# A buffer of its own, and an earlier load, for the fourth weight quarter of a Strassen-like block in an FFN

**Profiler page.** One profiled execution on the slowest core, in us unless ns is written; L12 is line 12 of the kernel. 1 busy time (PEld: TensorE's weight loads), 2 busy tenths in 40 slices (PEclk: granted clock), 3 DMA queues, 4 the chain that ended last, 5 costly groups with the idle time before them and its releaser, 6 DMA issues.

```text
span 508.6 us, 6554 instructions
## 1 busy us (share of the span) xinstructions
PE 498.1 (98%) x2442; PEld 405.2 (80%) x2442; DVE 380.2 (75%) x491; ACT 296.0 (58%) x375; POOL 102.9 (20%) x191
## 2 busy tenths in 40 slices
PE   8999999999999999999999999999999999999994
PEld 4888887888888888887787887888788888888883
DVE  4899869977666376788986778887697676474765
ACT  5885438645454367777774555636565453443747
POOL 1303220234220202120321010221122333220200
PEclk9999999999999999999999999999999999999998
DMA  7989474998978857859376938854569889748402
GB/s 253 378 264 365 130 221 146 326 335 278 285 245 305 280 186 247 316 160 320 95 230 201 310 134 299 276 184 128 190 214 360 293 286 304 257 141 275 159 5 83
DMA packets 77296, 120.33 MB, mean 237 GB/s; under 512 B 6191, under 2 KB 44761, under 8 KB 77137
## 3 DMA queue, kind: packets, MB, share of 16 engines
q1 hardware_dynamic: 67776, 93.34, 55.8%
q0 software_dynamic: 9184, 26.25, 15.4%
q10 hardware_dynamic: 304, 0.33, 0.2%
HBM read 107.56 MB, written 13.91 MB: 239 GB/s over the span
## 4 chain that ended last, share of the span: by engine, by line
PE 87%; DVE 4%; DMA 4%; ACT 2%; issue 1%; SPq 1%; DVEq 0%; ACTq 0%
PE acc L718 77%; PE turn L718 6%; PE side L718 3%; DMA raw<-in_ffn_w_gu 2%; ACT w_hi L1215 2%; DVE raw L1760 2%; DVE w_lo L1604 2%; DMA h<-in_x 1%; PE turn L758 1%; SPq L570 1%; ACT p L1314 0%; DVE h L2177 0%; DVE gate L2176 0%; SPq L489 0%; ACT res L1580 0%
## 5 line engine op out<-in xcount | busy, mean ns | idle before, releaser
L1604 DVE TENSOR_TENSOR w_lo<-raw,w_hi 128x2048 fp32r<-128x2048 f32 (+1 forms) x90 | 199.5, 2224 | 54.2 <-ACT w_hi L1215 54.1
L1215 ACT ACTIVATE w_hi<-raw 128x2048 fp32r<-128x2048 f32 (+1 forms) x90 | 167.1, 1866 | 88.1 <-PE acc L718 56.4
L718 PE MATMUL acc<-w_hi,hT_hi 128*128 128x512 f32 x432 | 169.9, 394 | 0.7 <-ACT w_hi L1495 0.3
L718 PE MATMUL acc<-w_hi,hT_lo 128*128 128x512 f32 x432 | 168.2, 390 | 0.0
L718 PE MATMUL acc<-w_lo,hT_hi 128*128 128x512 f32 x432 | 168.1, 389 | 0.0
L718 PEld LDWEIGHTS acc<-w_hi,hT_hi 128*128 128x128 f32 x432 | 81.0, 188 | 20.6 <-issue 2.2
L718 PEld LDWEIGHTS acc<-w_hi,hT_lo 128*128 128x128 f32 x432 | 81.1, 188 | 17.1
L718 PEld LDWEIGHTS acc<-w_lo,hT_hi 128*128 128x128 f32 x432 | 81.1, 188 | 16.6 <-DVE w_lo L2098 0.4
L626 POOL DMA_DIRECT2D act_in<-act_dram x92 | 50.1, 551 | 115.4 <-DMA act_dram<-act_sq 97.9
L718 PE MATMUL acc<-w_hi,a_hiT 128*128 128x512 f32 x176 | 68.5, 389 | 0.0
L718 PE MATMUL acc<-w_lo,a_hiT 128*128 128x512 f32 x176 | 68.5, 389 | 0.0
(11 more groups left out here) (253 smaller groups left out, 495.5 us busy)
## 6 DMA issues: line engine op xcount, KB each, us to landing
raw<-in_ffn_w_gu SPq DMA_DIRECT2D x78, 512.0 KB, 5.9
raw<-in_ffn_w_down SPq DMA_DIRECT2D x40, 512.0 KB, 6.3
raw<-in_w_in SPq DMA_DIRECT2D x24, 512.0 KB, 5.4
act_dram<-act_sq POOLq DMA_DIRECT2D x23, 256.0 KB, 5.4
act_in<-act_dram POOLq DMA_DIRECT2D x92, 64.0 KB, 4.4
raw<-in_w_out SPq DMA_DIRECT2D x8, 512.0 KB, 5.2
raw<-in_w_ple_gate SPq DMA_DIRECT2D x8, 512.0 KB, 5.0
raw<-in_ffn_w_gu SPq DMA_DIRECT2D x10, 256.0 KB, 6.3
```

Source lines behind the costliest of these rows:

```text
L718: return nc.tensor.matmul(o, lhsT, rhs, start=start, stop=stop, skip_group_check=True)
L1215: A(hi, raw_of(v), ACT.Copy).then_inc(hi_ready, 1)
L1604: V.tensor_tensor(lo, raw_of(v), hi.bitcast(F32), ALU.subtract).then_inc(lo_ready, 1)
```

**Starting point.**

- median of 3 runs: 509.51 us (509.09 to 510.55)
- profiled execution: time, span: 510.42 us, 508.6 us
- granted clock of TensorE, mean: 0.997
- busy: PE, DVE, ACT: 498.1 (98%), 380.2 (75%), 296.0 (58%) us
- chain that ended last: PE 87%, DVE 4%, DMA 4%, ACT 2%

**Computes.**

```python
def swiglu(x, w_gu, w_down):
    gate, up = jnp.split(x @ w_gu, 2, axis=-1)      # w_gu: 1024 x 5632
    return (jax.nn.silu(gate) * up) @ w_down        # w_down: 2816 x 1024
...
h = h + 0.5 * swiglu(rmsnorm(h, ffn1_norm), ffn1_w_gu, ffn1_w_down)
h = h + hybrid_mixer(rmsnorm(h, mix_norm), ...)
h = h + 0.5 * swiglu(rmsnorm(h, ffn2_norm), ffn2_w_gu, ffn2_w_down)
```

**Patch.** The quarter "21" gets a buffer `raw_s2` of 8 KiB per partition, in the memory of activation chunks 6 to 13. Its load is issued behind the second half of block 4 and ahead of block 5, without a wait, instead of behind block 5 and after s3 has been split. It is done in both FFNs.

```diff
         raw_s = at("raw_s", 14, [P, CH * N])
+        raw_s2 = at("raw_s2", 6, [P, CH * N])
...
             if q == "22":
                 return raw_s[:]
+            if q == "21":
+                return raw_s2[:]
             return raw[:, (U_GU[f] + (3 if q == "11" else 5)) % RING, :]
...
-                return quad(f, ("11", "11", "11", "12", "12", "11", "22")[j])
+                return quad(f, ("11", "11", "11", "12", "21", "11", "22")[j])
...
                 gu_unit(f, 4, 1)
+                gu_quad(f, "21")
                 for kh in range(2):
                     gu_unit(f, 5, kh)
-                sp.wait_ge(lo_ready, U + ITEM["s", 3] + 1)
-                gu_quad(f, "21")
...
-                    out, a, b = quad(f, "11"), quad(f, "12"), quad(f, "11")
+                    out, a, b = quad(f, "11"), quad(f, "21"), quad(f, "11")
```

**Forecast.** The prediction took TensorE, busy for 98% of the span, to bound the kernel; 1.9 us of waits plus 1.1 us of slow restart made 3.0 us, 509.5 to 506.5 us. It predicted 506.6 us, range 505.6 to 508.3.

**Effect.** Change in run time: -0.6%.

| | before | after |
|---|---|---|
| median | 509.89 us (509.00 to 510.55, 6 runs) | 506.89 us (506.49 to 507.09, 6 runs) |
| ratio of after to before, 95% interval | | 0.994 (0.9928 to 0.9953) |
| profiled execution: time, span | 510.42, 508.6 us | 506.87, 505.1 us |

The kernel is 3.0 us faster. The page after: the span, TensorE's busy time, and the chain that ended last by engine.

The account below looks back on a forecast made before the run.

Parts of the forecast that it names:

- The main cause: In front of s4, both FFNs: the late quarter load holds VectorE 4.51 us; loading earlier readies s4's low part 4.5 us sooner.
- TensorE's two waits: In front of s4, once in each FFN: both waits should vanish, saving 1.9 us together.
- slow work behind them: The 12 matmuls of s4 and next 24, both FFNs: slow running after the waits, 1.1 us in both, would go.
- TensorE also restarts slowly after them.: Behind the wait at s4: 12 matmuls take 3.01 and 3.02 for 2.72 us, 24 take 5.71 and 5.72 for 5.44.
- the fallback: For the whole kernel: without the slow restart coming back, only 1.9 us are gained, giving 507.6 us.
- The way to a slower kernel: At block 5's first half: the quarter queued ahead delays it, 3 us exposed per FFN, 512.5 us; slower by over 0.3%: 0.04.

**Why the prediction came true, and the step of it that was wrong.**

**The main cause was read rightly.** The fourth weight quarter was loaded late: its slot came free only when VectorE had made the low part of product s3, one of the seven products of the block algorithm. The load then took about 6 us, and VectorE stood up to 4.5 us for it before it could make the last difference of weight quarters and the low part of product s4, which TensorE needed next. With the quarter in a buffer of its own, loaded without that wait, TensorE's stall in front of s4 is gone in both FFNs, and 509.9 us become 506.9 us. Two runs show that it is the wait. With the new buffer but the load at its old place the kernel took 509.5 us, ratio 0.9997 to before; with the load behind block 5, where it had been, but without the wait, it took 506.7 us, as much as the change itself. A slip of reading that changes nothing: the prediction put the issue of the late load at 70.56 us, where its transfer starts; it was issued at 70.15 us.

The Trainium skill, page Perfetto Trace Analysis, section Optimization Strategy, says to look for the gaps on the engine that one is optimizing, to find what the semaphore there waits for, and to let that dependency start sooner or finish faster. The traces agree: a gap of 1.3 us on TensorE was cured by an earlier issue on SyncE, two engines back, and with the new buffer 5 us earlier were enough (64.51 instead of 69.61 us).

**The sum.** Forecast were 3.0 us, 1.9 us for TensorE's two waits and 1.1 us for slow work behind them; 3.0 us were measured between the medians. Between the two traces the gain of the first FFN is 1.72 us and that of the second 1.28 us, 3.00 us in all. The profiled spans differ by 3.5 us, but 0.55 us of that had arisen ahead of the change's first effect. That the sum came out to a tenth is in part luck, as the stalls differ from one execution to the next: from the last matmul ahead of s4 to the first behind block 5's second half, 37 starts that take 8.39 us in a stream, the profile that the forecast was made from has 10.11 and 9.68 us in the two FFNs, 3.0 us lost, and that of the new buffer with the load at its old place 9.75 and 9.35 us, 2.3 us lost.

**The wrong step: "TensorE also restarts slowly after them."** The prediction added 0.57 us in each FFN for a slow restart of TensorE, because the 12 matmuls of s4 took 3.01 instead of 2.72 us and the next 24 took 5.71 instead of 5.44 us. Part of this was another wait. The late quarter also delayed VectorE's next low part, for the second half of block 5, before:

```profile
82.04 2.28 DVE L1604 TENSOR_TENSOR w_lo<-raw,w_hi 128x2048 fp32r<-128x2048 f32 x1
```

It was ready at 84.32 us; TensorE could have started there at 84.24 and started at 84.37. With that low part made ahead of the 0.8 us of gated product, and everything else as before, the 24 matmuls took 5.44 us in both FFNs, while the 12 ahead of them still took 3.06 and 3.02. By the starts of the matmuls the 1.72 us of the first FFN are 1.32 us of delay of s4, 0.13 us of a second delay, and two slow starts: 12 matmuls took 2.85 us from the first start to the next one's due time (84.24 - 81.39) and the 24 behind took 5.58 (89.95 - 84.37), 0.13 and 0.14 us over 2.72 and 5.44. So about half of the 0.57 us was slow starting, one start behind each of two stalls; 0.13 us was the second stall, and 0.16 us belonged to the first, 1.32 us by the starts against 1.16 us of idle time. The total came out because the chain had counted all of it. It mattered for the fallback, "if the slow restart does not come back, 1.9 us remain", which took the 1.1 us for a thing apart from the waits: all of it stood behind the late load, and half of it was waiting.

A lower clock is no part of it. The granted clock in the stretch of the wait and in the two behind it, kernel before (start:end, length, busy time of PE, PEld, DVE, ACT and POOL, granted clock, DMA share, GB/s), was 1.00, which is the level of 2.4 GHz:

```profile
80.00:81.40 1.40, 0.24 (x2) 0.01 (x1) 1.40 (x2) 1.40 (x2) 0.00 (x0) 1.00 0.00 0
81.40:84.40 3.00, 3.00 (x13) 2.19 (x13) 3.00 (x4) 3.00 (x3) 0.00 (x0) 1.00 0.00 0
84.40:90.10 5.70, 5.70 (x25) 4.73 (x26) 5.70 (x6) 2.81 (x2) 0.56 (x1) 1.00 0.74 233
```

**The way to a slower kernel did not open.** The prediction's way to a slower kernel was that the quarter, ahead of block 5 in the same queue, would push block 5's first half back until TensorE waited for it. The quarter is issued at 44.99 us, in a stretch in which the next load has to wait for a ring slot anyway: block 5 is issued from 54.11 us, and from 54.14 us before. So the quarter used idle time of the queue. VectorE began the low parts of s3 and of block 5's first half at 67.67 us, where it had begun at 67.83 before.

**What to carry to other kernels.**

When the engine that bounds the kernel has one short stall, follow it back to the load's issue, and ask what that issue waits for: here it was the reuse of a buffer, and memory whose proper content is written only later in the FFN was free to take its place. Look at the starts of instructions and not only at idle times when you size such a stall: a late producer delays several consumers, and the second, shorter wait can look like slowness of the engine. Here it had no idle time on the row of the matmul, only on the row of its weight load. How far ahead to load is answered by when the data are read, in the kernel after from 69.9 us by ScalarE and from 72.1 us by VectorE; an issue at 45 us and one at 64.5 us gave the same time, though with the later one VectorE stood for 0.21 us.

**What the runs showed of the hardware.**

- The executions with the late load spread more. The load took 5.51 to 6.27 us from one FFN and one profile to the next, and the two kernels that waited for it in every run spread over 1.6 us (before, 508.96 to 510.54, 13 runs) and 1.3 us (new buffer with the load at its old place, 508.9 to 510.2, 10 runs); the two that did not wait spread over 0.6 us (the change, 506.49 to 507.09, 6 runs) and 0.3 us (load behind block 5 without the wait, 506.62 to 506.93, 4 runs). The two profiles of kernels that waited, before and new buffer alone, differ by 1.5 us (510.42 and 508.9): behind the late load TensorE lost 3.0 us in the one and 2.3 us in the other, and 0.77 us had arisen ahead of it (the same matmul starts at 79.84 and at 79.07 us). So the load is one source of the spread and not the only one; how much it sets run by run was not measured.
- A stall of TensorE costs more than its length. In front of s4 and of block 5's second half, the first matmul behind a stall took 0.50 instead of 0.39 us, the next began 0.33 or 0.34 us later instead of 0.227, and the stream behind it ended 0.13 to 0.18 us late, at a granted clock of 1.00. The weight loads suggest where this goes. The first weight load of s4, before and after:

```profile
81.39 0.19 PEld L718 LDWEIGHTS turn<-w_hi,hT_hi 128*128 128x128 f32 x1 [1.58 <-DVE w_lo L1604]
```

```profile
79.30 0.19 PEld L720 LDWEIGHTS turn<-w_hi,hT_hi 128*128 128x128 f32 x1
```

In the stream after, it starts 0.22 us ahead of its matmul (79.52), while the matmul before that one runs; behind the stall it starts together with its matmul (81.39), which is 0.11 us longer. The Trainium skill, page TensorE: Matmul & The Clock Gate, section Step-by-step: what each phase is for, has the weights of the next tile load while the matmul of this one runs. The stream of the kernel after agrees (79.30 and 79.52 us). That the uncovered weight load is the cost of a slow start is argued from these rows; no run changed it alone.
